# A mixture of experts whose eight experts are ordered and paired on chip, on 32-column TensorE tiles

## The edit

VectorE ranks the 8 experts by their count of tokens and puts them into 8 places, so that the largest is paired with the smallest, the second with the second smallest, and so on; the number of each place's first chunk is written to `order`. SyncE reads these numbers into registers and asks for the chunks in that order, and so none of this layer's chunks is asked for before the order is known; the 6 that ScalarE asked for ahead are asked for by SyncE too. A pair has 160 slots in five groups of 32: group 2, 3 and the split group hold 96 of the larger expert, group 1 holds 32 of the smaller, and group 0 holds 32 more of the smaller, or of the larger where it has at least 64 tokens more. TensorE uses 32-column tiles, four side by side: a step has four products of 512 columns, and the split group is four products of a quarter of the columns (128 instead of 2 x 256 in the first two products of the expert, 256 instead of 2 x 512 in the third). For w1 and w3 these short products come as a run of sixteen behind four steps of long ones.

The diff, cut to its core (left out: constants and declarations, the matching selection, copies and sums on VectorE and ScalarE in the new widths, and the reload after `overflow` in the new order):

```diff
@@ -121,7 +121,11 @@
     out["iota"] = np.broadcast_to(np.arange(16), (128, 16))
     out["group"] = np.broadcast_to(np.arange(16) // 4, (128, 16))
     out["tri"] = p <= q
-    out["slots"] = np.broadcast_to(np.arange(128), (128, 128))
+    places = [0, 7, 1, 6, 2, 5, 3, 4]
+    out["places"] = np.broadcast_to(np.array(places), (128, E1))
+    firsts = np.arange(E1) // 2 * (MOE1_CH // (E1 // 2)) + np.arange(E1) % 2
+    out["firsts"] = np.broadcast_to(firsts, (128, E1))
...
@@ -449,6 +455,10 @@

         more = A[:, 10000:10000 + RING * CHUNK_COLS].rearrange("p (r n) -> p r n", r=RING)

+        def first_chunk(eng, place):
+
+            return eng.value_load(order[0:1, place:place + 1], min_val=0, max_val=MOE1_CH - 12 * BLOCKS_1 // (E1 // 2) + 1)
+
         @block.sync
         def _(sp):
             for n in range(RING):
@@ -460,13 +470,23 @@
                 dst, landed = (ring, chunk_in[n]) if n < RING else (more, more_in[n - RING])
                 sp.dma_start(dst[:, n % RING, :], src).then_inc(landed.handle, 16)

-            with sp.Fori(1, FIRST_AT // RING + 1) as again:
+            with sp.Fori(1, FIRST_AT // RING) as again:
                 for n in range(RING):
                     ask(n, (again - 1) * RING + n + 1, again * RING + n)

-            with sp.Fori(1, BLOCKS_1) as i:
-                for n in range(2 * RING):
-                    ask(n, (i - 1) * 12 + (FIRST_AT + n + 1), i * 12 + (FIRST_AT + n))
+            sp.wait_ge(order_at.handle, 1)
+            blocks = BLOCKS_1 // (E1 // 2)
+            for p in range(E1 // 2):
+                first = [first_chunk(sp, 2 * p + j) for j in range(2)]
+                if p == 0:
+
+                    for n in range(2 * RING):
+                        ask(n, FIRST_AT - (RING - n - 1 if n < RING else 0),
+                            first[n % 2] + (FIRST_AT + n // 2 * 2))
+                with sp.Fori(1 if p == 0 else 0, blocks) as b:
+                    for n in range(2 * RING):
+                        ask(n, b * 12 + ((p * blocks - 1) * 12 + FIRST_AT + n + 1),
+                            first[n % 2] + b * 12 + (FIRST_AT + n // 2 * 2))

             at = FIRST_AT + MOE1_CH
             for n in range(RING):
...
@@ -1756,10 +1776,6 @@
                 a.wait_ge(*used.all())
                 a.dma_start(CTX, ctx_in).then_inc(*ctx_at.next(16))
                 a.dma_start(late[:, :], late_in[:, 0:LATE_AT["oddC"][0]]).then_inc(*pos_at.next(16))
-                a.wait_ge(*dve_done.all())
-                a.wait_ge(*evac.all())
-                for n in range(RING):
-                    load_more(a, FIRST_AT, n, more_in[n])

         def context_squares():

...
@@ -2179,6 +2195,10 @@

             return ap.rearrange("p t (e j) -> p t e j", j=2)[:, :, :, j]

+        sel_, xs_ = carve(8192, [2, 160]), carve(22300, [KD, 160])
+        splitT_ = flat(gT)[:, 512:640]
+        QUARTERS = [slice(32 * q, 32 * q + 32) for q in range(4)]
+
         def moe_shared(E, F, stream_at, combine, gate, aside):


...
@@ -2199,41 +2219,67 @@
             @block.vector
-            pos, tot = carve(B0 + 200, [2, E]), carve(B0 + 216, [2, E])
-            over_, mxc = carve(B0 + 240, [2, E]), carve(B0 + 280, [1])
-            pick, cap, spill = carve(9760, [E]), carve(9770, [E]), carve(9780, [E])
-            own, ownw = carve(9790, [2, E]), carve(9810, [2, E])
-
-            picked = pick.rearrange("p (e j) -> p e j", j=2)
+            tot, over_, mxc = carve(B0 + 216, [2, E]), carve(B0 + 240, [2, E]), carve(B0 + 280, [1])
+            product, moved = carve(9500, [4, E, E]), carve(9760, [E, E])
+            beats = product[:, 0, :, :]
+            vals, sorted_ = carve(9824, [4, E]), carve(9856, [4, E])
+            pos, count = vals[:, 0:2, :], vals[:, 2, :]
+            key, rank = carve(9888, [E]), carve(9896, [E])
+            extra, less = carve(9904, [P]), carve(9908, [P])
+            diff, weights = carve(9912, [2, P]), carve(9920, [2, E])
+            cap_of, cap, spill = carve(9936, [E]), carve(9944, [E]), carve(9952, [E])
+
+            def in_order(ap, n):
+
+                return tt(product[:, 0:n, :, :], ap.unsqueeze(2).to_broadcast([128, n, E, E]),
+                          moved.unsqueeze(1).to_broadcast([128, n, E, E]), ALU.mult)

             def slots_of():

-                position(E, pos, tot, spill)
-                both = spill.rearrange("p (e j) -> p e j", j=2)
-                tt(picked[:, :, 0], both[:, :, 0], both[:, :, 1], ALU.is_ge).then_inc(*dve_done.next())
-                link(tt(picked[:, :, 1], both[:, :, 0], both[:, :, 1], ALU.is_lt))
-                link(tt(own, pos, over(pick, 2), ALU.mult))
-                for j in range(2):
-                    ts(field(1 + j, P), of_pair(pos, j), -1.0, None, ALU.add).then_inc(*dve_done.next())
-                link(tt(field(0, P), of_pair(own, 0), of_pair(own, 1), ALU.add))
-                link(ts(field(0, P), field(0, P), -1.0 - SLOTS, None, ALU.add))
+                cp(vals[:, 3, :], C("firsts")).then_inc(*dve_done.next())
+                position(E, pos, tot, count)
+                link(stt(key, count, 16.0, C("iota")[:, 0:E], ALU.mult, ALU.subtract))
+                link(tt(beats, over(key, E), along(key, E), ALU.is_gt))
+                link(red(rank, beats, AX.X, ALU.add))
+                link(tt(moved, over(rank, E), along(C("places"), E), ALU.is_equal))
+                link(in_order(vals, 4))
+                link(red(sorted_, product, AX.X, ALU.add))
+                cp(order[0:1, :], sorted_[0:1, 3, :]).then_inc(*order_at.next())
+                by_two = sorted_[:, 2, :].rearrange("p (e j) -> p e j", j=2)
+                tt(less, by_two[:, :, 0], by_two[:, :, 1], ALU.subtract).then_inc(*dve_done.next())
+                pos_a, pos_b = [of_pair(sorted_[:, 0:2, :], j) for j in range(2)]
+                ts(field(1, P), pos_b, -1.0, None, ALU.add).then_inc(*dve_done.next())
+                ts(field(2, P), pos_a, -1.0, None, ALU.add).then_inc(*dve_done.next())
+                link(tt(diff, pos_a, pos_b, ALU.subtract))
+                link(ts(extra, less, 64.0, None, ALU.is_ge))
+                link(stt(diff, diff, 64.0, over(extra, 2), ALU.subtract, ALU.mult))
+                link(stt(field(0, P), pos_b, 33.0, diff, ALU.subtract, ALU.add))

             def weights_of():

-                for j in range(2):
-                    cp(field(4 + j, P), of_pair(comb[:, :, 0:E], j)).then_inc(*dve_done.next())
-                link(tt(ownw, comb[:, :, 0:E], over(pick, 2), ALU.mult))
-                link(tt(field(3, P), of_pair(ownw, 0), of_pair(ownw, 1), ALU.add))
+                link(in_order(comb[:, :, 0:E], 2))
+                link(red(weights, product[:, 0:2, :, :], AX.X, ALU.add))
+                w_a, w_b = [of_pair(weights, j) for j in range(2)]
+                cp(field(4, P), w_b).then_inc(*dve_done.next())
+                cp(field(5, P), w_a).then_inc(*dve_done.next())
+                link(tt(diff, w_a, w_b, ALU.subtract))
+                link(tt(diff, diff, over(extra, 2), ALU.mult))
+                link(tt(field(3, P), diff, w_b, ALU.add))

             def spilled():

-                link(ts(cap, pick, float(SLOTS), float(SLOTS), ALU.mult, ALU.add))
+                by_two = cap_of.rearrange("p (e j) -> p e j", j=2)
...
+                ts(less, extra, -1.0, 1.0, ALU.mult, ALU.add).then_inc(*dve_done.next())
+                link(ts(by_two[:, :, 1], extra, -32.0, 64.0, ALU.mult, ALU.add))
+                link(tt(beats, moved.rearrange("p j e -> p e j"), over(cap_of, E), ALU.mult))
+                link(red(cap, beats, AX.X, ALU.add))
                 link(tt(over_, pos, over(cap, 2), ALU.is_gt))
...
@@ -2291,8 +2339,8 @@
                     pe.wait_ge(hidT_at.handle, p * (3 * NB) + at["hT"])
                 for k in range(KD):
                     for t in range(2):
-                        last = mm(bank[k // 2][:, k % 2 * 192:k % 2 * 192 + 192],
-                                  htok[:, t, k * 128:k * 128 + 128], sel[:, t, :],
+                        last = mm(bank[k // 2][:, k % 2 * 160:k % 2 * 160 + 160],
+                                  htok[:, t, k * 128:k * 128 + 128], sel_[:, t, :],
                                   start=t == 0, stop=t == 1)
                     if k % 2:
                         last.then_inc(gathered.handle, 1)
...
@@ -2330,18 +2378,18 @@
                     mm(out[d // 2][:, d % 2, :], ybuf[:, d // 4, d % 4 * 128:d % 4 * 128 + 128],
                        selwT[:, 0:S], start=d % 2 == 0, stop=False)
                 pe.wait_ge(y_at.handle, p * 3 + (at["y"] + 3))
-                for d in range(4):
-                    for h, half in enumerate(HALVES):
-                        last = mm(out[2 * h + d // 2][:, d % 2, :], ysplit[half, d * 128:d * 128 + 128],
-                                  selwT[half, S:2 * S], start=False, stop=d % 2 == 1)
-                    if d % 2:
-                        last.then_inc(scattered.handle, 1)
```

(125 more changed lines are left out.)

## The computation

```python
SEQ, D_MODEL, N_EXPERTS, TOP_K, D_FF_EXPERT = 256, 1024, 8, 2, 3584

def swiglu(h, w1, w3, w2):
    return (jax.nn.silu(h @ w1) * (h @ w3)) @ w2

def moe_swiglu(h, router_w, router_b, w1, w3, w2):
    logits = (h @ router_w).astype(jnp.float32) + router_b.astype(jnp.float32)
    top_v, top_i = lax.top_k(logits, TOP_K)
    probs = jax.nn.softmax(top_v, axis=-1)
    combine = jnp.sum(jax.nn.one_hot(top_i, N_EXPERTS, dtype=jnp.float32) * probs[..., None], axis=-2)
    out = jnp.zeros_like(h)
    for e in range(N_EXPERTS):
        out = out + combine[..., e:e + 1].astype(h.dtype) * swiglu(h, w1[e], w3[e], w2[e])
    return out
```

## Baseline

| | before |
|---|---|
| median of 3 runs (lowest, highest) | 2591.14 us (2589.96, 2599.2) |
| the profiled execution | 2587.38 us |
| its span, from the first to the last instruction | 2585.6 us |
| TensorE (PE) busy | 2419.4 us, 94% of the span |
| PE's weight loads (PEld) busy | 1518.9 us, 59% |
| VectorE (DVE), ScalarE (ACT) busy | 552.1 us, 429.9 us |
| mean granted TensorE clock | 0.971 of full speed |
| weights and inputs read from DRAM | 657.11 MB |
| chain of waits that ended last | PE 89%, DVE 6%, ACT 3% |

### Profiler output for the unedited kernel

How to read it: one execution, slowest core, us unless ns; L and a number is a source line. 1 busy time by engine, 2 the same in 40 slices (tenths; PEclk the granted TensorE clock), 3 DMA queues, 4 the chain that set the end, 5 groups by cost and what they waited for, 6 DMA issues and landing times.

```text
span 2585.6 us, 37599 instructions
## 1 busy us (share of the span) xinstructions
PE 2419.4 (94%) x15604; PEld 1518.9 (59%) x15605; DVE 552.1 (21%) x1176; ACT 429.9 (17%) x821; POOL 35.1 (1%) x28
## 2 busy tenths in 40 slices
PE   7998899999999888999999999999998897777998
PEld 5787778888787765444444444455445556564544
DVE  2234221001234333000100010010003314812222
ACT  2223211001133213001110110010002134221101
POOL 0001100000001100000000000000000000000000
PEclk9999999999999989999999999999999998889999
DMA  8335453443334564999899989989992112646996
GB/s 338 130 136 207 163 198 123 154 147 131 130 129 178 199 263 194 385 394 393 327 382 393 370 350 384 393 329 387 393 392 89 49 49 100 243 171 283 422 422 287
DMA packets 92010, 659.79 MB, mean 255 GB/s; under 512 B 10112, under 2 KB 11520, under 8 KB 12288
## 3 DMA queue, kind: packets, MB, share of 16 engines
q1 hardware_dynamic: 87840, 636.52, 63.1%
q10 hardware_dynamic: 4064, 21.67, 2.1%
HBM read 657.11 MB, written 1.05 MB: 255 GB/s over the span
## 4 chain that ended last, share of the span: by engine, by line
PE 89%; DVE 6%; ACT 3%; issue 2%; DMA 0%; DVEq 0%; ACTq 0%
PE bank L439 87%; PE bank L2405 1%; DVE arena L3525 1%; PE bank L2411 0%; DVE arena L720 0%; DMA hT<-pos_dram 0%; DVE arena L3469 0%; DVE xT L835 0%; PE bank L1139 0%; ACT L815 0%; ACT arena L812 0%; PE bank L1698 0%; ACT arena L815 0%; DVE arena L3496 0%; DVE arena L3364 0%
## 5 line engine op out<-in xcount | busy, mean ns | idle before, releaser
L439 PE MATMUL bank<-arena 64*64 64x64 f32 (+7 forms) x7472 | 846.8, 359 | 42.1 <-DVE arena L3525 12.9
L439 PEld LDWEIGHTS bank<-arena 64*64 64x64 f32 (+3 forms) x7472 | 479.3, 148 | 409.9 <-issue 328.8
L439 PE MATMUL bank<-hT,ring 128*128 128x256 f32 (+1 forms) x2432 | 591.7, 404 | 19.6 <-ACT hT L745 10.7
L439 PEld LDWEIGHTS bank<-hT,ring 128*128 128x128 f32 x2432 | 470.0, 194 | 129.2 <-issue 66.6
L439 PE MATMUL bank<-ring,arena 128*64 128x256 f32 (+3 forms) x3088 | 531.9, 501 | 5.9 <-DVE weight L2896 3.3
L439 PEld LDWEIGHTS bank<-ring,arena 128*64 128x64 f32 (+1 forms) x3088 | 231.4, 138 | 307.7 <-issue 266.4
L439 PE MATMUL bank<-arena,ring 128*128 128x256 f32 (+3 forms) x944 | 206.3, 380 | 1.6 <-issue 1.6
L439 PEld LDWEIGHTS bank<-arena,ring 128*128 128x128 f32 (+3 forms) x944 | 171.5, 184 | 34.0 <-issue 4.6
L2452 DVE TENSOR_TENSOR arena<-arena,bank 128x512 f32<-128x512 f32 x28 | 19.2, 687 | 758.6 <-PE bank L439 758.6
L439 PE MATMUL bank<-arena,const 128*128 128x256 f32 (+4 forms) x240 | 69.5, 442 | 34.4 <-ACT arena L698 10.8
L439 PE MATMUL bank<-ring,hT 128*32 128x512 f32 x576 | 78.3, 648 | 21.1 <-ACT hT L638 13.0
(11 more groups left out here) (369 smaller groups left out, 1106.2 us busy)
## 6 DMA issues: line engine op xcount, KB each, us to landing
ring<-stream_dram SPq DMA_DIRECT2D x402, 1024.0 KB, 7.1
arena<-stream_dram SPq DMA_DIRECT2D x204, 1024.0 KB, 8.6
arena<-stream_dram ACTq DMA_DIRECT2D x12, 1024.0 KB, 13.7
arena<-late_dram ACTq DMA_DIRECT2D x1, 2432.0 KB, 8.3
const<-const_dram ACTq DMA_DIRECT2D x1, 1664.0 KB, 11.9
xT<-x_dram ACTq DMA_DIRECT2D x1, 1024.0 KB, 14.9
hT<-ctx_dram ACTq DMA_DIRECT2D x1, 1024.0 KB, 5.7
late<-late_dram ACTq DMA_DIRECT2D x1, 1024.0 KB, 7.6
```

The source lines that it names most:

```text
L439: return nc.tensor.matmul(out, lhsT, rhs, start=start, stop=stop)
```

## Expected

TensorE bounds the layer before, weight transfers after: start near 1004 us, 835 us of chunks and some 11 us end the stage near 1850 instead of 1953, 103 us less; with some allowance, 2497 us, range 2478 to 2550.

## Timing with the edit

Change in run time: -3.6%.

| | before | after |
|---|---|---|
| median | 2591.05 us | 2500.43 us |
| lowest, highest | 2589.96, 2599.2 | 2495.21, 2502.53 |
| ratio to before, 95% interval | | 0.9641 [0.9616, 0.9666] |
| span of the profiled execution | 2585.6 us | 2499.9 us |
| PE busy | 2419.4 us, 94% | 2292.7 us, 92% |

The account below looks back on a forecast made before the run.

Parts of the forecast that it names:

- four 32-column products run side by side at full rate: In this layer's TensorE steps after the change: eight such instructions of 512 columns add 0.86 us.
- TensorE's pace: TensorE's time for a block of 12 chunks after the change: 26.6 us for columns and transposes, 27.5 us with issue.
- the bound then passes to the transfers at 422 GB/s: In this layer, weights and not TensorE set the time: 336 chunks of 1.049 MB take 835 us, against TensorE's 805.
- the weights start only behind the routing: This layer's weight transfers begin only once the order is known, near 1004 us, and not ahead of it.
- Ranking on VectorE: Ordering the experts before the layer adds about 2 us, which the gather, shorter by a sixth, gives back.
- the flow of the weights over the whole layer: 336 chunks at 422 GB/s take 835 us from near 1004 us, so the last lands near 1839 us.
- The 11 us: Time from the last chunk's landing to the stage's end, for the last products and the scatter: some 11 us.
- The sum: Start near 1004 us, 835 us of chunks and some 11 us: stage ends near 1850 instead of 1953, 103 us less.
- lumpy release of buffers: Allowance in this layer for buffers freed unevenly, taken out of the 103 us gain; a margin of 9 us.
- the short products would not overlap: Rival: short products each take their own 0.107 or 0.215 us, a block 42 us, kernel about 2865 us; slower 0.06.
- transfers would stay at 391 GB/s: Rival: this layer's weights keep the old pace, the stage ends near 1916 us, kernel near 2553 us; no chance of its own.

## Review

### Why the prediction was right, and where its terms were off

**The main cause.** Before, TensorE alone bounded this layer: a block of 12 chunks took 32.10 us at 100% PE busy while weights came at 391 GB/s, and with every transfer from the second block on cut in half it still took 32.09 us and the kernel 2595.01 us (ratio 1.0011). After, TensorE needs 26.97 us for a block, measured with the transfers halved (2453.82 us), but full transfers need 29.81 us at 422 GB/s, and that is the block's time. The measured gain of 91 us (2591.05 to 2500.43, where 2497 was predicted) is the distance from TensorE's old pace to the pace of the transfers; it is not the whole of what TensorE was relieved of.

The blocks alone give (32.10 - 29.81) x 28 = 64 us of it. The rest lies between the blocks: before, a pair took 236.3 us, of which its 7 blocks are 224.7 and its gathers and scatters 11.6. After, the transfers run on behind those too, and a pair is due every 84 x 2.485 = 208.7 us, as a chunk takes 2.485 us at 422 GB/s. That is 27.6 us less for each pair, 110 us for the four; the late start of the weights takes about 14 us back, and two places where TensorE stands still (last section) some 4 us. No run here separates what the ordering of the experts and what the narrower tiles give to TensorE's shorter block.

**That four 32-column products run side by side at full rate** was read from another layer's products (0.86 us for eight instructions of 512 columns). It held. Sixteen short products have the columns of one long step of four. With the transfers halved, three runs of four long steps and sixteen short products took 12.92 us from their first start to the start of what follows (1101.00 to 1113.92), 4.31 us each, where five times 0.86 us are 4.30.

**TensorE's pace** was estimated at 27.5 us a block, 26.6 for the columns and the rest for issuing short instructions. Measured 26.97: the fear that short products are limited by their issue was larger than the effect. In these three runs 192 instructions, half of them short, went by in 13.10 us, 68 ns each.

**That the bound then passes to the transfers at 422 GB/s** was the decisive step, and it held: the chain of waits turned from PE to DMA, and 120 us in the middle of the layer show 422 GB/s. The rate had been read from another stage of the same kernel. The Trainium skill (HBM Reference, Specifications) gives about 425 GB/s for a core that streams alone; the trace agrees, with 422. Where TensorE was relieved in another way, by leaving out three quarters of the split group's columns of w1 and w3 on the old tiles, the kernel took 2483.07 us at the same 422 GB/s.

**That the weights start only behind the routing** was counted, with the order known near 1004 us. In after the first bytes move at 1009.3 us, and 5.3 us is also what this execution had lost before the layer. With the order written into the program and the first chunks asked for ahead, the kernel took 2485.33 us, 15 us less by the medians; within the layer it was 13.6 us.

**Ranking on VectorE** was put at 2 us, given back by a shorter gather. The first block's first product comes 23.5 us behind the layer's first product, against 20.7 before, and the gather's 32 instructions took 7.13 us against 6.87: they gave nothing back. It made no difference, since the transfers set the time by then.

**The term that was mis-sized** is the flow of the weights over the whole layer. The sum had 835 us for 336 chunks, which is 422 GB/s from the first byte to the last, and 11 us for the last products and the scatter behind them; with the start near 1004 us the stage was to end near 1850. It ended at 1865.96. The 11 us were right: the last chunk was asked for at 1831.16 us and landed 24.4 us later, at 1855.6, and the first sum into xT came 10.4 us behind that. SyncE's timeline and issues, then the chain of waits:

```profile
1831.16 0.33 SPq L471 DMA_DIRECT2D arena<-stream_dram  x1
```

```profile
arena<-stream_dram SPq DMA_DIRECT2D x1, 1024.0 KB, 24.4
```

```profile
1845.78 4.51 PE bank L445 x64
...
1851.32 8.91 PE bank L445 x96
...
1861.09 4.84 PE bank L445 x32
...
1865.96 0.30 DVE xT L855
```

So the chunks took 846 us and not 835. About 4 us of the difference lie behind two places where TensorE stands still and frees no buffer (last section): there the rate fell to 380 GB/s for 24 us and to 388 GB/s for 23 us. Some 2 us more are the start (381 GB/s up to 1020 us) and stretches at 420 and 421; the rest is not settled.

By the sum the stage was to get 103 us shorter, which gives 2488 us. From the transposes of the first pair's selection matrix to the first sum it got 92.5 us shorter, and the kernel 91 us by the medians. The predicted 2497 us held a margin of 9 us for lumpy release of buffers. It was about the right size, but the standstills that make the lumps were not foreseen, and that the number came within 4 us is in part luck.

**The rivals.** That the short products would not overlap (2865 us) is refuted by the 4.31 us of a run of them with its long steps. That transfers would stay at 391 GB/s (2553 us) is refuted by 422 GB/s in the same stretch.

**What the runs of short products are worth.** With transfers halved, short products behind each long step instead of in runs cost 23 us, as VectorE's 0.70 us gating product then leaves TensorE waiting 0.69 us in each block. With full transfers the same edit gives 2503.13 us against 2500.43, and the intervals of their ratios overlap: this part of the change contributes nothing that could be measured, as the wait for chunks covers it.

### What to carry to other kernels

A stage of weights that are used once has two paces, TensorE's and the transfers'. Read the second in a stage of the same kernel where buffers are never short, before counting columns: the gain of a cheaper TensorE ends there (here 2.3 of 5.1 us a block). To find out which of the two holds a stage, halve its transfers and leave the instructions as they are; two such runs, of before and of after, settled the question here. Once transfers bound a stage, what counts is when the first is asked for and what follows the last (14 and 10 us here), and finer ordering on TensorE counts for nothing until it is the bound again.

### What the hardware showed that was not expected

TensorE stands still for 6.5 us at two places of the layer, with nothing in the profile that it waits for. Both are where its loop over the first three pairs jumps back; ahead of the last pair, which is code of its own, there is no such gap. TensorE's timeline of after, and of the kernel after with halved transfers:

```profile
1242.72 10.77 PE L445 MATMUL bank<-ring,arena 128*32 128x512 f32 x128 [6.51 <-issue]
```

```profile
1221.87 10.64 PE L445 MATMUL bank<-ring,arena 128*32 128x512 f32 x128 [3.72 <-issue]
```

In the second kernel no weights moved in that gap, and the DMA view of 1217.5 to 1222.5 us shows what did (queue, packets, MB, share):

```profile
q8 instruction: 2, 0.03, 2.3%
```

So with an idle queue the gap at the jump is 3.7 us, with two packets of instructions in it, and beside weights at 421 GB/s it is 6.5 us. The kernel before jumps back at the same place without a gap; a block of it has 176 products with as many weight loads, a block of after 352. The Trainium skill (Runtime: NRT & Kernel Launch, Instruction fetch mechanics) says that a taken branch to a page outside the two that are held at the moment forces a fetch before execution goes on. The gap and the packets fit that; that before, with some 1060 products and weight loads in the three blocks of its loop, jumps back without a gap is not explained by it, and no run here took the jump away. The cause stays open. Behind the 6.5 us in which TensorE did nothing the granted clock was at its lower level, 1.2 GHz, for the first stretch (windows of after):

```profile
1240.00:1245.00 5.00, 2.28 (x12) 1.00 (x16) 0.62 (x4) 0.00 (x0) 0.00 (x0) 0.50 1.01 418
1245.00:1250.00 5.00, 5.00 (x68) 2.66 (x64) 0.00 (x0) 0.00 (x0) 0.00 (x0) 0.84 0.87 360
```

The 128 instructions behind the gap took 10.77 us, and the same 128 ahead of the last pair's mark 8.95. The second gap, which ends at 1453.62 us, is alike (6.48 us, and 11.13 us for the 128). Together that is most of what sets after's second pair, from mark to mark, apart from its third, which has no such jump: 211.3 and 203.3 us. With the transfers halved the two take 204.5 and 199.0 us. The transfers went on through the gap, into free buffers, and dipped to 360 GB/s behind it. The second and third pair of after together take 414.6 us for 168 chunks, 2.47 us a chunk: close to the transfers' own pace, so they hide most of the gap.
